# One more strip for the second fullest expert: a table of expert capacities changed in a transformer step

### What does this kernel compute?

```
def moe_swiglu(h, w_router, w_g, w_u, w_d):
    t = h.reshape(-1, D_MODEL)
    logits = (t @ w_router).astype(jnp.float32)
    top_v, top_i = lax.top_k(logits, TOP_K)
    top_w = jax.nn.softmax(top_v, axis=-1)
    gate = jnp.sum(jax.nn.one_hot(top_i, N_EXPERTS) * top_w[..., None], axis=1)
    out = jnp.zeros_like(t)
    for e in range(N_EXPERTS):
        out = out + gate[:, e:e + 1] * swiglu(t, w_g[e], w_u[e], w_d[e])
    return out.reshape(shp)
```

### Which lines change?

`ITEM_STRIPS` and `ITEM_RANK` get new numbers. The expert at place 1 of the order now has four strips (128 tokens) where it had three. Places 2 to 4 keep three, places 5 to 7 keep two. The expert at place 1 is still the third item. The sequence of strips becomes 4, 2, 4, 2, 3, 2, 3, 3: two-strip items follow both four-strip items, and the two items at the end have three each. The threshold in the computation of `cap` follows (0.5 becomes 1.5), and the clearing of 32 rows of `selT` goes, since the seventh item now has three strips. The constants derived from the table (`THREES`, now two instead of three, and `OTHERS`) follow by themselves.

```
-ITEM_STRIPS = (4, 2, 3, 3, 2, 3, 2, 3)
-ITEM_RANK = (0, 7, 1, 2, 6, 3, 5, 4)
+ITEM_STRIPS = (4, 2, 4, 2, 3, 2, 3, 3)
+ITEM_RANK = (0, 7, 1, 6, 2, 5, 3, 4)
...
-            ts(cap, order, 0.5, -float(STRIP), ALU.is_gt, ALU.mult)
+            ts(cap, order, 1.5, -float(STRIP), ALU.is_gt, ALU.mult)
             link(ts(over, order, 4.5, -float(STRIP), ALU.is_gt, ALU.mult))
...
                     tt(e_hidden[0:rows, :], up, e_gate[0:rows, :], ALU.mult).then_inc(e_hid, 1)
-                    if ch == 1 and isinstance(i, int) and i == FIXED - 1 and rows < OVER_CAP:
-                        dve.memset(selT[rows:OVER_CAP, :], 0.0)
```

### What did one profiled run look like?

How to read it: one execution, slowest core, us unless ns; L and a number is a source line. 1 busy time by engine, 2 the same in 40 slices (tenths; PEclk the granted TensorE clock), 3 DMA queues, 4 the chain that set the end, 5 groups by cost and what they waited for, 6 DMA issues and landing times.

```text
span 1872.7 us, 31871 instructions
## 1 busy us (share of the span) xinstructions
PE 1725.2 (92%) x14271; PEld 1067.6 (57%) x14271; DVE 612.7 (33%) x1021; ACT 517.8 (28%) x823; POOL 92.3 (5%) x106
## 2 busy tenths in 40 slices
PE   4899998999997799997899998999999899988997
PEld 2799987988886689997533333334333333323333
DVE  0577676544442657766400010101001011100101
ACT  2355534333332435543100011112111111111111
POOL 3020031000000010022000000000000000000000
PEclk8899998999998999999799998999999999998998
DMA  9364585567775444445577899999999999999990
GB/s 336 120 231 142 180 293 164 199 231 270 261 271 182 151 158 147 159 157 194 190 295 274 316 391 394 393 396 389 394 390 391 394 393 393 393 394 394 394 380 33
DMA packets 229844, 525.68 MB, mean 281 GB/s; under 512 B 5172, under 2 KB 11522, under 8 KB 229712
## 3 DMA queue, kind: packets, MB, share of 16 engines
q1 hardware_dynamic: 227456, 519.68, 75.2%
q0 software_dynamic: 2256, 4.01, 0.9%
HBM read 521.93 MB, written 1.74 MB: 280 GB/s over the span
## 4 chain that ended last, share of the span: by engine, by line
PE 73%; DMA 10%; DVE 6%; SPq 6%; ACT 2%; issue 1%; POOL 1%; DVEq 0%; ACTq 0%; POOLq 0%
PE ps L1900 12%; PE ps L1946 10%; PE ps L1485 9%; PE ps L1486 9%; PE ps L1487 9%; SPq L496 6%; PE ps L1887 5%; DMA raw<-in_w_e_gate_dram 4%; PE ps L1906 4%; PE ps L1894 4%; DMA raw<-in_w_ff_down_dram 3%; PE ps L1491 3%; DVE wlo L939 2%; PE ps L1962 2%; PE ps L1546 1%
## 5 line engine op out<-in xcount | busy, mean ns | idle before, releaser
L1485 PE MATMUL ps<-acts_hi,whi 128*128 128x256 f32 x1600 | 465.8, 291 | 29.4 <-DVE wlo L939 12.4
L1486 PE MATMUL ps<-acts_lo,whi 128*128 128x256 f32 x1600 | 456.2, 285 | 0.0
L1487 PE MATMUL ps<-acts_hi,wlo 128*128 128x256 f32 x1600 | 456.0, 285 | 0.0
L1485 PEld LDWEIGHTS ps<-acts_hi,whi 128*128 128x128 f32 x1600 | 310.5, 194 | 52.1 <-issue 41.1
L939 DVE TENSOR_TENSOR wlo<-raw,whi 128x1024 fp32r<-128x1024 f32 (+1 forms) x220 | 266.6, 1246 | 219.4 <-ACT whi L616 219.3
L1486 PEld LDWEIGHTS ps<-acts_lo,whi 128*128 128x128 f32 x1600 | 310.9, 194 | 0.8 <-issue 0.7
L1487 PEld LDWEIGHTS ps<-acts_hi,wlo 128*128 128x128 f32 x1600 | 310.4, 194 | 0.0
L616 ACT ACTIVATE whi<-raw 128x1024 fp32r<-128x1024 f32 (+1 forms) x220 | 222.0, 1049 | 122.1 <-DMA raw<-in_w_ff_down_dram 46.8
L1894 PE MATMUL ps<-raw,KTt 128*32 128x512 f32 x384 | 169.2, 597 | 4.2 <-DMA raw<-in_w_e_gate_dram 4.2
L1900 PE MATMUL ps<-e_raw,KTt 128*32 128x512 f32 x1056 | 154.0, 592 | 0.0
L1446 DVE TENSOR_TENSOR big<-ps,big 96x512 f32<-96x512 f32 x28 | 19.2, 687 | 407.2 <-ACT big L864 407.2
(11 more groups left out here) (307 smaller groups left out, 2028.7 us busy)
## 6 DMA issues: line engine op xcount, KB each, us to landing
e_raw<-in_w_e_down_dram SPq DMA_DIRECT2D x40, 2048.0 KB, 19.3
raw<-in_w_e_up_dram SPq DMA_DIRECT2D x32, 2048.0 KB, 19.5
e_raw<-in_w_e_gate_dram SPq DMA_DIRECT2D x32, 2048.0 KB, 17.7
raw<-in_w_ada_dram SPq DMA_DIRECT2D x24, 2048.0 KB, 10.9
raw<-in_w_e_gate_dram SPq DMA_DIRECT2D x24, 2048.0 KB, 16.8
e_raw<-in_w_e_up_dram SPq DMA_DIRECT2D x24, 2048.0 KB, 19.1
raw<-in_w_in_dram SPq DMA_DIRECT2D x22, 2048.0 KB, 9.0
raw<-in_w_e_down_dram SPq DMA_DIRECT2D x16, 2048.0 KB, 19.3
```

The lines of the kernel that those rows point to most:

```text
L1485: mm(out, a_hi, b_hi, start=start, stop=False, skip_group_check=shared)
L1486: mm(out, a_hi, b_lo, start=False, stop=False, skip_group_check=shared)
L1487: return mm(out, a_lo, b_hi, start=False, stop=stop, skip_group_check=shared)
```

### What were the times without the change?

| what | value |
|---|---|
| time, median of 3 runs | 1874.53 us (1873.96 to 1877.06) |
| profiled execution: its own time | 1874.53 us |
| profiled execution: span from first to last instruction | 1872.7 us |
| PE busy | 1725.2 us (92%) |
| DVE busy | 612.7 us (33%) |
| ACT busy | 517.8 us (28%) |
| mean granted clock of PE, full is 1 | 0.963 |
| bytes read from memory | 521.93 MB |

### What was predicted before the run?

The prediction took weight transfers, 113.0 us an item, to bound items 2 to 6, and PE items 0 and 7. Adding 27.4 us of idle transfers and 7.3 at the end to 1874.53 gave 1909.2 us, range 1901 to 1916.

### What happened to the run time?

New time over old: 1.0184, so slower.

The changed kernel takes 1909.62 us (median of four runs, 1907.98 to 1911.66), the one before 1874.78 (1873.96 to 1877.06). The ratio is 1.0184, with a 95% interval of 1.0171 to 1.0197: 34.8 us slower, against 34.7 forecast (1909.2 us). The profiled execution has a span of 1907.8 us.

What follows compares the result with a forecast made beforehand.

Steps and rivals of the forecast that it cites:

- Transfers pace the experts at 113.0 us an item: From item 2 until the last item, weight transfers set the pace, 113.0 us an item; two-strip items end waiting for gate weights.
- No item saved: Eight items remain; the rival, larger capacity saving an overflow item, meant about 1789 us, chance 0.01.
- The wide item at 157.1: New four-strip item 2: item 0's 154.3 us less 0.9 of waiting plus 3.7 of scatter, bounds 156.8 to 158.9.
- 27.4 us of idle transfers: Items 2 and 3: time the transfers lose behind the four-strip item, 157.1 + 96.3 - 226.0 us.
- the twins: Stretches of the old trace matching those of the new sequence from item 2 on, whose measured times the forecast added.
- 16.6 us of free delay: PE delay that queued loads hide: gate loads land 24.7 us after issue when PE waits, 8.1 when transfers wait.
- the other pair of landings: Later part of item 0: the other reading of the queue, 13.6 us free, so 30.5 us lost.
- The lower clock behind the wait: New item 6, starting behind a transfer wait, might run at granted clock 0.99: 0 to +1.8 us, taken as 0.
- the sum of 719.7: From item 2's start to PE's end of experts: 157.1 + 96.3 + 226.0 + 240.3 us, +34.7.
- The buffer hides all: Rival at item 2: queued loads hide the whole 44.1 us excess, leaving +7.3, 1881.8 us; chance 0.06 for all or much.
- The transfers catch up: Rival after item 2: loads run faster after the drain, PE alone sets time, -0.9, 1873.6 us; chance 0.04, partial forms included.
- the order's end at +7.3: Last two items: two three-strip items after the last transfer-set moment, 240.3 us, where 233.1 stood.

### Why was the prediction right, point by point?

- Transfers pace the experts at 113.0 us an item: the changed kernel's items 4 and 5 took 1644.90 - 1418.67 = 226.2 us, and halved loads set the two-strip items free.
- No item saved: still eight, and the page of the changed kernel has the same 521.93 MB read.
- The wide item at 157.1: 157.0 measured. Its first product didn't come late behind the scatter, the cause that the upper bound allowed for. That bound's sum was off: item 0's 154.3 us hold the 0.91 of waiting already, so with the scatter it is 154.3 + 3.7 = 158.0, not 158.9.
- 27.4 us of idle transfers, taken from the twins: 157.0 + 97.0 - 226.2 = 27.8. The other way to it, 16.6 us of free delay from two landing times, was confirmed at 16.7. The reading by the other pair of landings (11.1, so 13.6 free) fell.
- Item 3 as item 1: 97.0 for 96.3. Items 6, 7 as items 2, 3: 240.3 for 240.3. The lower clock behind the wait, for which I left 0 to 1.8 us, cost item 6 nothing (120.2 at clock 1.00).
- From item 2's start to PE's end that makes 720.5 us, 0.8 over the sum of 719.7. Two things outside the sum nearly cancel: the start of item 2 came 1.2 us later, before the change acts (it is in item 0's start too), and the tail was shorter, 22.6 for 24.2 us. So the forecast of the stretch is good to 0.8 us, and the agreement of the times to 0.1 us is luck.
- The rivals. The buffer hides all: would have left 390 GB/s and 1882 us; the dent is there. The transfers catch up: items 3 and 5 end in waits for transfers, and the rate never passes 394 in the changed kernel's slices. The loads of items 4 and 5 landed at 113.1 us an item, no faster after the drain than before it. By the Trainium skill, HBM Reference, section Specifications, a core that streams alone measures about 425 GB/s, and by that the time would have been an estimated 1880. No item of this case's traces reaches that rate (394 at most), and the measured 1909.6 us stand against it.

What the prediction didn't say, and the runs show: the parts of the change don't add. I priced the order's end at +7.3 beside the wide item's 27.4, which is right as a sum over the new sequence. But the strips alone cost 34.6 and the order alone 6.9. The new order moves a loss of 7 us from behind the wide item to the end and gains nothing.

### What carries over to other kernels?

Where a stream of loads sets the pace, as it did here, price a longer step by the stretch it makes, not by its own time: what is above the pace is free up to the queue's lead (issue to landing when waiting, less issue to landing when drained), lost beyond it, and fully laid bare behind the last wait for the stream. Look for the twins of each new neighbourhood in the old trace before adding anything up, and check with one edit at a time, as two edits can share one loss. At the end of such a stream, count all the work that stands behind the last load that is waited for, not behind the last one that lands.

### What I had not expected of the hardware

The tail after the experts isn't constant. Its scatter of 16 multiplications took 7.01 us in the kernel before and 5.41 in the changed one, behind the same wait of 3.24 us. The difference is in when the clock fell. In the kernel before the scatter ran at a granted clock of 0.50 (1.2 GHz) from its first multiplication, and rose only in its last sixth (0.63). In the changed one it began at 1.00 (2.4 GHz), fell after 1.8 us and stayed near 0.50 to the last sixth (0.60). With the two-strip item at the end, behind a wait of 2.44 us, it ran at 1.00 throughout and took 3.69. First before, then the changed kernel:

```profile
1851.90 7.01 PE L1962 MATMUL ps<-big 96*128 96x256 f32 x16 [3.24 <-DVE big L1459]
```

```profile
1888.63 5.41 PE L1960 MATMUL ps<-big 96*128 96x256 f32 x16 [3.24 <-DVE big L1457]
```

That is 1.6 us, near half of the 3.7 us taken as the bound of no change. The kernel with the strips alone, which has the same capacities as the changed one, took 7.03 in the same place, and the order alone took 5.41. So it isn't a property of the change, and what decides when the clock falls is not shown.
